# Gate columns inside the value projection, and channel sums in three bf16 parts, in a two-layer decoder kernel

**Trace summary.** The page is one execution under the profiler, slowest core; times in us unless marked ns, Lnnn a source line. Parts: engine busy times, 40 slices in busy tenths (PEclk is TensorE's granted clock), DMA queues, the critical chain, the costliest instruction groups (busy, mean ns, idle before and its releaser), DMA issues.

```text
span 595.1 us, 20157 instructions; the slowest of 8 cores (592.4 to 595.1 us)
## 1 busy us (share of the span) xinstructions
PE 573.3 (96%) x7432; PEld 462.1 (78%) x7468; DVE 428.4 (72%) x958; ACT 337.3 (57%) x683; POOL 214.5 (36%) x240
## 2 busy tenths in 40 slices
PE   6899999999999999999999999999999999999995
PEld 4446887766777667787777888888888888888885
DVE  3485687778777787766757977777777777777764
ACT  3586573886667866665665245444444444444442
POOL 1004401422333213331444345444454444444332
PEclk9799999999999999999999999999999999999999
DMA  8999904666677776335557730211121111211012
GB/s 226 335 327 271 182 5 142 187 205 178 162 214 233 180 221 173 139 108 107 121 99 153 166 143 37 74 70 63 65 72 71 63 70 63 76 66 66 31 65 72
DMA packets 26433, 78.85 MB, mean 132 GB/s; under 512 B 2977, under 2 KB 5665, under 8 KB 26338
## 3 DMA queue, kind: packets, MB, share of 16 engines
q1 hardware_dynamic: 18864, 66.60, 32.5%
q0 software_dynamic: 6784, 10.49, 12.5%
q10 hardware_dynamic: 690, 0.48, 0.3%
HBM read 61.30 MB, written 26.74 MB: 148 GB/s over the span
## 4 chain that ended last, share of the span: by engine, by line
PE 93%; DMA 2%; DVE 2%; issue 2%; ACT 1%; SPq 0%; DVEq 0%; ACTq 0%
PE ps L461 51%; PE ps L454 29%; DMA main<-w_gla 2%; PE ps L519 1%; PE ps L692 1%; PE ps L591 1%; PE ps L601 1%; PE ps L609 1%; PE ps L594 1%; PE ps L627 1%; PE ps L635 1%; PE ps L538 1%; PE ps L528 1%; PE ps L570 1%; PE ps L578 1%
## 5 line engine op out<-in xcount | busy, mean ns | idle before, releaser
L461 PE MATMUL ps<-main 128*128 128x128 bf16 x5440 | 319.2, 219 | 0.2
L461 PEld LDWEIGHTS ps<-main 128*128 128x128 bf16 x5440 | 309.5, 98 | 5.4 <-issue 0.8
L454 PE MATMUL ps<-main 128*128 128x512 bf16 x780 | 181.1, 380 | 7.9 <-issue 2.8
L454 PEld LDWEIGHTS ps<-main 128*128 128x128 bf16 x816 | 76.4, 98 | 88.5 <-issue 7.2
L1133 ACT ACT_TABLE_LOAD x16 | 20.5, 1283 | 119.0 <-DVE main L1509 119.0
L1772 POOL TENSOR_TENSOR main<-main 128x1024 bf16<-128x1024 f32 x13 | 30.9, 2375 | 150.8 <-ACT main L1030 146.4
L1799 POOL TENSOR_TENSOR main<-main 128x512 f32<-128x512 f32 x15 | 19.1, 1273 | 104.7 <-ACT main L1149 104.7
L1084 ACT ACTIVATE main<-ps 128x256 bf16<-128x256 f32 x64 | 23.6, 384 | 52.6 <-PE ps L594 52.6
L1794 POOL TENSOR_TENSOR main<-main 128x512 bf16<-128x512 f32 x33 | 42.1, 1280 | 10.6 <-DVE main L1558 4.3
L1762 POOL TENSOR_TENSOR main<-main 128x512 f32<-128x512 f32 x30 | 38.1, 1269 | 21.3 <-ACT main L1020 21.3
L1505 DVE BATCH_NORM_STATS2 main<-ps 128x6 f32<-128x512 f32 x34 | 23.6, 697 | 29.8 <-PE ps L454 29.8
(11 more groups left out here) (144 smaller groups left out, 763.7 us busy)
## 6 DMA issues: line engine op xcount, KB each, us to landing
main<-w_gla SPq DMA_DIRECT2D x24, 512.0 KB, 10.7
main<-x SPq DMA_DIRECT2D x17, 512.0 KB, 4.9
main<-st SPq DMA_DIRECT2D x16, 512.0 KB, 9.1
x_kept<-main SPq DMA_DIRECT2D x16, 512.0 KB, 8.3
sts<-main SPq DMA_DIRECT2D x16, 512.0 KB, 3.9
main<-w_cmlp POOLq DMA_DIRECT2D x32, 256.0 KB, 9.0
main<-x_kept SPq DMA_DIRECT2D x16, 512.0 KB, 4.0
y<-main SPq DMA_DIRECT2D x15, 512.0 KB, 2.8
```

Source lines behind the costliest of these rows:

```text
L454: done = pe.matmul(ps[:, 0:512], lhsT=hT[:, kt, :], rhs=w3[:, kt, c0:c0 + 512], start=(kt == 0), stop=(kt == 7))
L461: done = pe.matmul(ps[:, col(r)], lhsT=w3[:, kt, c0 + r * 128:c0 + r * 128 + 128], rhs=hT[:, kt, :], start=(kt == 0), stop=(kt == 7))
```

**Starting point.**

| | before |
|---|---|
| time, median of 3 runs | 596.46 us (596.39 to 597.35) |
| span of the profiled execution | 595.1 us (cores 592.4 to 595.1) |
| TensorE matmul busy | 573.3 us, 96% |
| VectorE busy | 428.4 us, 72% |
| ScalarE busy | 337.3 us, 57% |
| GpSimd busy | 214.5 us, 36% |
| mean granted TensorE clock, by core | 0.990 to 0.996 |

**Task.**

```python
h = rmsnorm(x, norm_g[0])                          # layer 0: gated linear attention
q, k, v, gate, a_low = split(h @ w_in)             # widths 512, 512, 1024, 1024, 16
gate_logit = a_low @ w_a_up + b_a_up               # 16 -> 512
log_a = log_sigmoid(gate_logit) / 16
o, s_new = gla_chunked(q, k, v, log_a, s0)         # 4 heads, state 128 x 256 each
x1 = x + (rmsnorm(o, g_onorm) * silu(gate)) @ w_out

h = rmsnorm(x1, norm_g[1])                         # layer 1: token-mixing MLP
u, v, gate = split(h @ w_in2)                      # 1024 each
mixed = w_spatial @ layernorm(v) + b_spatial       # lower triangle, chunks of 128
x2 = x1 + (u * mixed * silu(gate)) @ w_out2
y = rmsnorm(x2, norm_final)
# rmsnorm(x, g) = x * rsqrt(mean(x * x) + 1e-6) * g
```

**Modification.** From tile 5 on, the 16 gate columns stand in the weights between k and v, and the value projection is done in three pieces of 272 (16 gate and 256 value columns), 512 and 256 columns. The gate columns so come out with tokens on the partitions; VectorE copies them, transposes them in blocks of 32, and spreads them by a product with a mask. From tile 8 on, and for the final norm, GpSimd's tree ends with two subtractions that split the float32 sum into three numbers, of which TensorE reads the upper 16 bits as bf16 and adds them in three matmuls. In an MLP step ScalarE's square and GpSimd's tree for the next tile come before those of the final norm.

```diff
-            gla_alow(s)
-            gla_v(s, 0)
+            gla_va(s)
+            gla_vb(s)
             gla_gate_up(s)
-            gla_v(s, 1)
+            gla_vc(s)
...
+        def project_cols(ps, hT, c0, n):
+            for kt in range(8):
+                done = pe.matmul(ps[:, 0:n], lhsT=hT[:, kt, :], rhs=w_in_A[:, kt, c0:c0 + n], start=(kt == 0), stop=(kt == 7))
+            return done
+        def gla_va(t):
...
+            project_cols(ps, hT_buf(t), 1024, 272).then_inc(va_pe, 1)
+        def gla_vb(t):
...
+            project_cols(ps, hT_buf(t), 1296, 512).then_inc(v_pe[0], 1)
+        def gla_vc(t):
...
+            project_cols(ps, hT_buf(t), 1808, 256).then_inc(v_pe[1], 1)
...
         def ones(n):
             ps = fresh(pe, "ones", n)
+            if n >= NSPL:
...
+                pe.wait_ge(tree_pool, tree_at(n, 5))
+                for i in range(3):
+                    done = pe.matmul(ps[:, 0:128], lhsT=onesB[:, :], rhs=top(acc[:, i, :]), start=(i == 0), stop=(i == 2))
+                done.then_inc(ones_pe, 1)
+                return
             pe.wait_ge(tree_pool, tree_at(n, 3))
-            pe.matmul(ps[:, 0:128], lhsT=onesD[:, :], rhs=acc[n % 2][:, :], start=True, stop=True).then_inc(ones_pe, 1)
+            pe.matmul(ps[:, 0:128], lhsT=onesD[:, :], rhs=acc[:, n % 2, :], start=True, stop=True).then_inc(ones_pe, 1)
...
+        def gla_alow_turned(t):
+            n = t - NFU + 1
+            dve.wait_ge(va_pe, n)
...
+            dve.tensor_copy(out=a_tok[:, 0:16], in_=banks[bk("va", t)][:, 0:16]).then_inc(atok_dve, 1)
+            dve.wait_ge(atok_dve, n)
+            dve.transpose(out=a_turn[:, :], in_=a_tok[:, :]).then_inc(aturn_dve, 1)
+            dve.wait_ge(aturn_dve, n)
+            dve.wait_ge(gu_pe, t - 1)
+            dve.tensor_tensor(out=aT[t % 2].rearrange("p (a b) -> p a b", a=4),
+                              in0=a_turn.unsqueeze(1).to_broadcast([128, 4, 32]),
+                              in1=rmask4.unsqueeze(2).to_broadcast([128, 4, 32]), op=ALU.mult).then_inc(alow_dve, 1)
...
# ScalarE, MLP step
+            if s + 2 < NT:
+                norm_sq(NT + s + 2)
             mlp_sqf(s - 1, 0)
             if s < NT - 1:
                 mlp_sqf(s - 1, 1)
-            if s + 2 < NT:
-                norm_sq(NT + s + 2)
...
# GpSimd, tree(n); tree_f(t) gets the same two subtractions
+            if n >= NSPL:
+                for i in range(2):
+                    pool.wait_ge(tree_pool, tree_at(n, 3 + i))
+                    pool.tensor_tensor(out=acc[:, i + 1, :], in0=acc[:, i, :], in1=top(acc[:, i, :]),
+                                       op=ALU.subtract).then_inc(tree_pool, 1)
...
# GpSimd, MLP step
             mlp_z(s - 1, 1)
+            if s + 2 < NT:
+                tree(NT + s + 2)
             if s < NT - 1:
                 tree_f(s - 1)
-            if s + 2 < NT:
-                tree(NT + s + 2)
```

More of the change, by code:

```diff
@@ L18 @@
 EPS = 1e-6
-TOTAL = 207360
+TOTAL = 208896
 NPRO = 4
+NFU = 5
 NDIR = 4
+NSPL = 8
 NX = 5
@@ L30 @@
 A_CAST = ("dve", "dve", "act", "dve") + ("dve", "act", "dve", "dve") * 2 + ("dve", "act") * 5 + ("dve",) * 2
-BANKS = "0123456701235460127546301725463017542630175462013620371542610542637261705430261753246017624531072150"
+BANKS = "012345670123546012754630172546301754263017546201362037154261054263726170543026175324"
 class Carver:
@@ L122, in build @@
     wA_base = pa.off
-    w_in_A = pa.alloc([8, 3 * D], BF16)
+    w_in_A = pa.alloc([8, 3 * D + 16], BF16)
     wA_end = pa.off
@@ L133, in build @@
     onesD = pa.alloc([128], F32)
+    onesB = pa.alloc([128], BF16)
     vecT = pa.alloc([36], F32)
@@ L140, in build @@
     aT = [pa.alloc([128], BF16) for _ in range(2)]
+    a_tok = pa.alloc([32], BF16)
+    a_turn = pa.alloc([32], BF16)
     dmask_p = pa.alloc([512], BF16)
@@ L148, in build @@
     sqb = pa.alloc([D], F32)
-    acc = [pa.alloc([128], F32) for _ in range(2)]
+    acc = pa.alloc([3, 128], F32)
     lnt = pa.alloc([128], F32)
@@ L172, in build @@
     mask_p, mask_s = cst[:, 128:256], cst[:, 256:384]
-    bmask4 = cst[:, 384:388]
+    bmask4, rmask4 = cst[:, 384:388], cst[:, 388:392]
     R8 = cst[:, 392:520]
@@ L224, in build @@
     x2g = B1.alloc([8, 128], F32)
-    accf = [B1.alloc([128], F32) for _ in range(2)]
+    accf = B1.alloc([3, 128], F32)
     lnf = B1.alloc([128], F32)
@@ L320, in build @@
     v_pe, v_act = [sem("v0_pe"), sem("v1_pe")], [sem("v0_act"), sem("v1_act")]
+    va_pe, va_act, atok_dve, aturn_dve = sem("va_pe"), sem("va_act"), sem("atok_dve"), sem("aturn_dve")
     g_pe, g_act = [sem("g0_pe"), sem("g1_pe")], [sem("g0_act"), sem("g1_act")]
@@ L340, in build @@
     bank_of, holder, pe_clock, free_at = {}, [None] * 8, [0], [0] * 8
-    PE_NS = {"ws": 500, "wsum": 1000, "ones": 200, "alow": 150, "gu": 230, "v": 1730, "g": 1730, "q": 1790, "k": 1790,
+    PE_NS = {"va": 940, "vc": 880, "ws": 500, "wsum": 1000, "ones": 200, "alow": 150, "gu": 230, "v": 1730, "g": 1730, "q": 1790, "k": 1790,
              "kT": 230, "sc": 230, "o": 440, "S": 220, "ogT": 450, "out": 1790, "Ss": 220, "oTs": 300, "os": 440,
              "ogTs": 450, "outs": 1790, "vv": 1730, "gg": 1790, "u": 1790, "mix": 230, "y": 1790, "onesf": 200}
-    KEPT_NS = {"ws": 1500, "wsum": 16000, "ones": 1300, "alow": 600, "gu": 3000, "v": 2000, "g": 7000, "q": 1600, "k": 1600,
+    KEPT_NS = {"va": 2600, "vc": 2000, "ws": 1500, "wsum": 16000, "ones": 1300, "alow": 600, "gu": 3000, "v": 2000, "g": 7000, "q": 1600, "k": 1600,
                "kT": 900, "sc": 1500, "o": 5200, "S": 3500, "ogT": 1400, "out": 2600, "Ss": 3500, "oTs": 1500, "os": 6000,
@@ L363, in emptied @@
             "alow": lambda: (alow_dve, t + 1),
+            "va": lambda: (va_act, t - NFU + 1),
+            "vc": lambda: (v_act[1], t + 1),
             "gu": lambda: (sp_act, 2 * t + 1),
@@ L418, in tree_at, with top @@
     def tree_at(n, k):
-        return 3 * (n - NDIR) + k
+        return 3 * (n - NDIR) + 2 * max(n - NSPL, 0) + k
+    def top(v):
+        return v.bitcast(BF16).rearrange("p (n two) -> p n two", two=2)[:, :, 1]
     def wA_parts(i):
@@ L427, in wA_dst @@
         b, kp = wA_parts(i)
-        c0 = b * 512
+        c0 = b * 512 + (16 if b > 1 else 0)
         return w_in_A[:, 2 * kp:2 * kp + 2, c0:c0 + 512]
@@ L508, in ones_direct @@
                 pe.wait_ge(tree_dve, n + 3)
-                done = pe.matmul(ps[:, 0:128], lhsT=onesD[:, :], rhs=acc[n % 2][:, :], start=True, stop=True)
+                done = pe.matmul(ps[:, 0:128], lhsT=onesD[:, :], rhs=acc[:, n % 2, :], start=True, stop=True)
             else:
@@ L517, in ones @@
             ps = fresh(pe, "ones", n)
+            if n >= NSPL:
+                if n == NSPL:
+                    pe.wait_ge(zero_pool, 2)
+                pe.wait_ge(tree_pool, tree_at(n, 5))
[3 more added lines that the diff above has]
+                return
             pe.wait_ge(tree_pool, tree_at(n, 3))
-            pe.matmul(ps[:, 0:128], lhsT=onesD[:, :], rhs=acc[n % 2][:, :], start=True, stop=True).then_inc(ones_pe, 1)
+            pe.matmul(ps[:, 0:128], lhsT=onesD[:, :], rhs=acc[:, n % 2, :], start=True, stop=True).then_inc(ones_pe, 1)
         def gla_alow(t):
@@ L542, in gla_v @@
             ps = fresh(pe, "v", (t, j))
-            project(ps, hT_buf(t), w_in_A, 1024 + j * 512, 2 + j if t == 0 else None).then_inc(v_pe[j], 1)
+            project(ps, hT_buf(t), w_in_A, 1040 + j * 512, 2 + j if t == 0 else None).then_inc(v_pe[j], 1)
+        def project_cols(ps, hT, c0, n):
[3 more added lines that the diff above has]
+        def gla_va(t):
+            ps = fresh(pe, "va", t)
+            if t == NFU:
+                pe.wait_ge(alow_cast, 2)
+            wait_h(pe, t)
+            project_cols(ps, hT_buf(t), 1024, 272).then_inc(va_pe, 1)
+        def gla_vb(t):
+            ps = fresh(pe, "v", (t, 0))
+            project_cols(ps, hT_buf(t), 1296, 512).then_inc(v_pe[0], 1)
+        def gla_vc(t):
+            ps = fresh(pe, "vc", t)
+            project_cols(ps, hT_buf(t), 1808, 256).then_inc(v_pe[1], 1)
         def gla_g(t, j):
             ps = fresh(pe, "g", (t, j))
-            project(ps, hT_buf(t), w_in_A, 2048 + j * 512, 4 + j if t == 0 else None).then_inc(g_pe[j], 1)
+            project(ps, hT_buf(t), w_in_A, 2064 + j * 512, 4 + j if t == 0 else None).then_inc(g_pe[j], 1)
         def gla_q(t):
@@ L586, in gla_o @@
             pe.wait_ge(v_act[1], t + 1)
+            if t >= NFU:
+                pe.wait_ge(va_act, t - NFU + 1)
             if not first:
@@ L708, in ones_f @@
             if t == NT - 2:
-                pe.wait_ge(treef_pool, 3 * t + 2)
-                pe.matmul(ps[:, 0:128], lhsT=onesD[:, :], rhs=accf[t % 2][:, :], start=True, stop=False)
+                pe.wait_ge(treef_pool, 5 * t + 2)
+                pe.matmul(ps[:, 0:128], lhsT=onesD[:, :], rhs=accf[:, 0, :], start=True, stop=False)
                 pe.wait_ge(sqf_act, 2 * t + 2)
@@ L721, in ones_f @@
             else:
```

(62 more changed lines are left out.)

**Outcome.** About level: a run takes 0.34% more time than it did.

| | before | after |
|---|---|---|
| time, median | 596.48 us (596.39 to 597.35) | 599.14 us (598.77 to 599.16) |
| ratio to before | | 1.0034, 95% interval 1.0021 to 1.0046 |
| span of the profiled execution | 595.1 us | 597.6 us (cores 595.1 to 597.6) |
| GpSimd busy | 214.5 us | 245.9 us |
| VectorE busy | 428.4 us | 444.1 us |

A forecast was written before the change was run, and what follows sets the result against it. It took TensorE, busy 96% of the span, to set the end: 596.5 us less 5.9 saved plus 9.1 of waits for GpSimd's products gives 599.7. It predicted 599.6 us, range 592.5 to 603.5.

The forecast's parts named there:

- The columns taken off TensorE count in full: GLA steps: eight gate matmuls (0.29 us) go, 128 columns (0.06 us) return; 0.23 x 12 = 2.8 us saved.
- Two float32 sums for six bf16 matmuls save 0.16 us an MLP step: MLP steps on TensorE: 0.50 us becomes about 0.34, 2.4 us over 15 steps; nine GLA sums save 0.7 more.
- The subtractions add 2.6 us to GpSimd's chain in a step: GpSimd, MLP step: two dependent subtractions in each of two trees, each about 0.46 us and a 0.20 us wait.
- The new order starts GpSimd about 0.8 us earlier: MLP step: next tree first uses ScalarE's idle time; square ends near 424.5, so GpSimd starts 0.8 us before 425.30.
- The products had 0.72 us of slack: MLP step before: GpSimd's products end at 433.31, TensorE starts the output projection at 434.03.
- the products come 1.3 us too late: MLP step after: GpSimd's products end near 435.2, where TensorE wants them at 433.86.
- Half of the delay is paid, 0.65 us a step: 14 MLP steps: a held-up step gives the next chain more time; average 0.65 us paid each, 9.1 us.

**Why the prediction was right.**

It forecast 599.6 us, slower than before; 599.14 us was measured. The mechanism was the one forecast. That the number came so close is in part luck: the gain of the new order and the slack of the products were both misread and nearly cancel, and the first MLP steps wait more than the later ones, which wait less than forecast.

The main cause, as forecast: GpSimd's four subtractions in an MLP step delay the products that TensorE's output projection needs, and TensorE waits in every one of 14 steps, 8.5 us in all. That is more than it is spared: 3.8 us in the GLA steps and some 0.15 us in each of the MLP steps. With the MLP's sums put back to float32 and all else kept, the steps fell from 15.58 us on average to 15.12 us and the kernel took 593.08 us, 4.0 us less than the kernel before on the same chip.

- **The columns taken off TensorE count in full: right.** With the gate columns alone the kernel took 594.36 us for 597.06. The trace gives 0.26 us in most of the twelve GLA steps and 2.9 us in all; 0.23 us and 2.8 us were forecast, and the times differ by 2.7 us.
- **Two float32 sums for six bf16 matmuls save 0.16 us an MLP step: right.** 0.50 us became 0.34 us. In the GLA steps a split sum saves 0.13 us in steps with a sample group and 0.05 us in the plain ones; 0.08 was forecast, for nine sums; ten are split there. The twelve GLA steps together got 3.8 us shorter, 3.5 was forecast.
- **The subtractions add 2.6 us to GpSimd's chain in a step: 2.2 us.** The chain is two trees of additions, for the two channel sums, and behind them on the same queue the products. Each subtraction took 0.40 us, not 0.46, and its wait was shorter. From the start of the first tree to the start of the products it is 5.52 us in the kernel before (425.30 to 430.82) and 7.69 us after (439.14 to 446.83).
- **The new order starts GpSimd about 0.8 us earlier: mostly 0.36 us.** The forecast read one step of the kernel before, and it was one of few in which GpSimd starts late. There 8.73 us pass from the start of its first tree to the output projection (425.30 to 434.03); in the next step, and in most others, it is 9.10 us. With the new order and float32 sums it is 9.46 us (420.88 to 430.34), so the order brings 0.73 us against the step that was read and 0.36 us against most.
- **The products had 0.72 us of slack: mostly 0.95 us.** It is the same step. In the one behind it the products end at 448.20 us and TensorE starts the projection at 449.15:

```profile
440.05 1.27 POOL L1799 TENSOR_TENSOR main<-main 128x512 f32<-128x512 f32 x1 [6.74 <-ACT main L1149]
...
445.57 2.63 POOL L1794 TENSOR_TENSOR main<-main 128x512 bf16<-128x512 f32 x2
...
449.15 1.95 PE L461 MATMUL ps<-main 128*128 128x128 bf16 x32
```

- **So the products come 1.3 us too late: 1.0 us in the settled steps.** 2.2 of subtractions, less 0.36 and 0.95, and 0.15 because TensorE gets there earlier, make 1.0 us, and the waits of two neighbouring steps, 0.39 and 0.63 us, make the same. Order and slack together make 1.3 us where 1.5 was forecast, as both were read from the same unusual step; the rest of the difference is the cheaper subtractions.
- **Half of the delay is paid, 0.65 us a step: right in kind, 0.51 us in the settled steps, the last eight.** ScalarE's square starts 7.92 and 7.93 us after the value projection in two neighbouring steps, although TensorE had waited 0.90 us in one and 0.39 us in the other. The chain is timed by the value projection, which comes before the wait, so a held-up step gives the next one time: steps of 16.72, 15.06, 16.17, 15.08, 15.87, 15.36 us, settling at 15.38 and 15.57 (core 6). Taking 14.97 us for a step without waits (15.12 less the 0.15 us that the shorter sums bring), the fourteen steps hold 218.1 - 209.6 = 8.5 us of waits; 9.1 was forecast. The total is so near because the first six steps wait more, 0.75 us on average on core 1. In the chains that feed the first four of them GpSimd starts 9.4 to 9.95 us after the value projection instead of 9.11, for which the forecast has no term.

The halving holds for the new order only, and here the order was worth far more than its earlier start. With the order of before, and all else as after, the kernel took 609.46 us for 597.06. There the first tree needs the second half of the output projection, which itself waits for GpSimd: a ring, 10.32 us from the tree's start to the output projection and 5.79 us back, and the step is as long as the ring, 16.11 us.

The Trainium skill, in "GPSIMD Engine Reference", section "3.1 Elementwise — side-by-side cycle accounting", gives a two-input GpSimd operation about 2.6 cycles an element, which at its 1.2 GHz is an estimate of 2.2 ns, beside a fixed dispatch time. The trace agrees: 1.27, 0.73 and 0.45 us for 512, 256 and 128 columns are 2.1 ns a column and about 0.2 us fixed. So a small operation is dear there: the 128-column subtraction has a quarter of the columns of the first addition and costs a third of it.

**What to carry to other kernels.**

A saving on the busiest engine counts only if what pays for it on another engine stays inside the slack of the next hand-over. Here 0.15 us of TensorE time a step was bought with 2.2 us of GpSimd time in front of a hand-over with 0.95 us of slack. Read such a slack from several steps, as one step can be an exception. When a queue gets longer, look at what starts it: here work started by something ahead of TensorE's wait gave half of a delay back, and work started by TensorE's output behind the wait gave back nothing.

**What the runs showed of the hardware.**

One wait cost more than itself. In the kernel after with the order of before put back, TensorE waited 2.5 us in the first held-up step on core 6, and afterwards its granted clock was 0.60 of full speed on average over the next 3.9 us, between the level of 2.4 GHz before and that of 1.2 GHz. The columns are the stretch, its length, the busy time of PE, PEld, DVE, ACT and POOL with instructions, the granted clock, the DMA share and GB/s:

```profile
345.00:351.60 6.60, 6.55 (x72) 4.46 (x70) 3.27 (x6) 2.08 (x3) 5.39 (x11) 1.00 0.17 69
351.60:354.10 2.50, 0.01 (x1) 0.00 (x0) 2.11 (x4) 1.29 (x2) 2.39 (x2) 1.00 0.00 0
354.10:358.00 3.90, 3.87 (x43) 3.90 (x44) 1.37 (x3) 0.92 (x4) 0.00 (x0) 0.60 0.02 4
358.00:362.00 4.00, 4.00 (x72) 4.00 (x70) 2.06 (x7) 2.56 (x6) 0.46 (x1) 0.96 0.01 2
```

All eight cores waited 2.5 us in that step; on three the 32 matmuls behind the wait took 1.95 us as ever, on five 2.35 to 3.23 us. Core 1 is one of the three, its clock stayed at 1.00: its step was 17.67 us, that of core 6 was 19.26 us, so the lower clock cost 1.6 us. Why five cores lost the clock and three kept it after the same wait is open. In the kernel after, whose longest wait is 1.6 us by the same row of the profile, the granted clock was 1.00 on all eight cores from 330 to 590 us.
